# Attention steps taken between the projection units of a two-layer transformer kernel

### What is the reference?

```python
for layer in range(DEPTH):                       # DEPTH = 2
    (fox_qkv, fox_f, dsa_qkv, idx_q, idx_k, idx_w,
     c_q, c_kv, k_r, band_qkv) = jnp.split(x @ w_in[layer], IN_SPLITS, axis=-1)
    mixed = jnp.concatenate([
        _fox_group(fox_qkv, fox_f, b_forget[layer]),            # causal, with forget decay as a bias
        _dsa_group(dsa_qkv, idx_q, idx_k, idx_w, t5_rel_bias),  # keys chosen by top-k of index scores
        _mla_group(c_q, c_kv, k_r, ...),                        # latent q, k, v with rope
        _chunk_band_group(band_qkv, chunk_rel_bias[layer]),     # relative bias
    ], axis=-1)
    x = _layer_norm(ALPHA * x + mixed @ w_out[layer], ln1_g[layer], ln1_b[layer])
    ffn = _moe(x, ...)
    x = _layer_norm(ALPHA * x + ffn, ln2_g[layer], ln2_b[layer])

# index scores of the dsa group, for one chunk of queries
dots = jnp.einsum('bqhd,bsd->bqhs', iq_c, idx_k)
score = jnp.einsum('bqhs,bqh->bqs', jax.nn.relu(dots), iw_c)
score = jnp.where(s_pos < limit, score, -jnp.inf)
_, sel = lax.top_k(score, n_sel)                 # n_sel = 64
```

### What does the change do?

The units are taken in another order (fox, band, dsa instead of dsa, fox, band). A softmax step's parts now stand between units of the projection, with two banks for projection jobs instead of four. The logits are written into the tile of the probabilities. The ReLU of the index products is written back into PSUM, where DVE reads them. The low part of the mixed values is made by DVE from PSUM instead of by GpSimd, and the second copy by ACT is gone. ACT makes all high parts of `w_out`. The output projection accumulates in parts by groups of heads.

```diff
-    UNITS = [(IQ, 256), (IK, 256), (CKV, 256), (FOX + 512, 256 + NH), (DSA, 256), (DSA + 256, 256),
-             (DSA + 512, 256), (FOX, 256), (FOX + 256, 256), (BAND, 256), (BAND + 256, 256), (BAND + 512, 256)]
+    UNITS = [(IQ, 256), (IK, 256), (CKV, 256), (FOX + 512, 256 + NH), (FOX, 256), (FOX + 256, 256),
+             (BAND, 256), (BAND + 256, 256), (BAND + 512, 256), (DSA, 256), (DSA + 256, 256), (DSA + 512, 256)]
+    SPLIT = [0, 1, 2, 3, 4, 5, 6, 7, 8, 9, 12, 10, 13, 11, 14, 15]
+    JOB_BANK, PROBS_BANK, PV_BANK = 6, 2, 4
+    OUT_BANK = (6, 0)
...
                 def job(j):
-                    if j >= 4:
-                        pe.wait_ge(job_sb, done(layer, job_sb, j - 3))
-                    return ps[:, 4 + j % 4, :]
+                    if j >= 2:
+                        pe.wait_ge(job_sb, done(layer, job_sb, j - 1))
+                    return ps[:, JOB_BANK + j % 2, :]
...
-                query_key(0)
-                query_key(1)
-                rows(ps[:, 4 + 13 % 4, :], layer, 11, tiles=(1,)).then_inc(job_ps, 1)
-                for i in range(STEPS):
-                    if i + 2 < STEPS:
-                        query_key(i + 2)
-                    if i == 1:
-                        pe.wait_ge(job_sb, done(layer, job_sb, NJOBS))
-                    transpose_probs(i)
-                    if i >= 1:
-                        values(i - 1)
-                values(STEPS - 1)
-                for t in range(NT):
-                    pe.wait_ge(mixed_lo_sb, done(layer, mixed_lo_sb, 1 + max(i for i in range(STEPS) if PLAN[i][2] == t)))
-                    for u in range(NOUT):
-                        last = three(ps[:, 2 * t + u // 2, 256 * (u % 2):256 * (u % 2 + 1)], layer, NIN + u,
-                                     slice(t * P, (t + 1) * P), 0, 256, False, t == 0)
+                def out_part(t, chunks, units, first=False, final=False):
+                    for u in units:
+                        if t == 0 and first:
+                            pe.wait_ge(w_lo_ready, done(layer, w_lo_ready, 2 * SPLIT.index(NIN + u) + 2))
+                        wh, wl = high_part(NIN + u), in_slot(NIN + u, 256, raw_r)
+                        o = ps[:, OUT_BANK[t] + u // 2, 256 * (u % 2):256 * (u % 2 + 1)]
+                        for c in chunks:
+                            xh, xl = mixed_hi[:, c, t * P:(t + 1) * P], mixed_lo[:, c, t * P:(t + 1) * P]
+                            for i, (a, b) in enumerate(((xh, wh), (xl, wh), (xh, wl))):
+                                last = nc.tensor.matmul(o, a, b[:, c, :], ...)
...
+                query_key("fox", 0)
+                project_t(8, 6)
+                query_key("fox", 1)
+                transpose_probs("fox", 0)
...
+                project_t(9, 7)
+                pe.wait_ge(mla_t_sb, done(layer, mla_t_sb, 1))
+                transpose_probs("fox", 1)
+                values("fox", 0)
+                project_rows(10, 8)
+                values("fox", 1)
+                pe.wait_ge(job_sb, done(layer, job_sb, 10))
+                query_key("band", 0)
+                project_t(11, 9)
+                query_key("band", 1)
+                transpose_probs("band", 0)
+                project_t(12, 10)
+                query_key("mla", 0)
+                transpose_probs("band", 1)
+                values("band", 0)
+                project_rows(13, 11)
+                query_key("mla", 1)
+                transpose_probs("mla", 0)
+                values("band", 1)
+                pe.wait_ge(job_sb, done(layer, job_sb, 13))
+                pe.wait_ge(mixed_lo_sb, done(layer, mixed_lo_sb, plan("band", 0) + 1))
+                out_part(0, FOX_C + BAND_C, (0, 1), first=True)
+                query_key("dsa", 0)
+                values("mla", 0)
+                pe.wait_ge(job_sb, done(layer, job_sb, 14))
+                out_part(0, FOX_C + BAND_C, (2, 3), first=True)
+                transpose_probs("mla", 1)
+                query_key("dsa", 1)
+                transpose_probs("dsa", 0)
+                pe.wait_ge(mixed_lo_sb, done(layer, mixed_lo_sb, plan("mla", 0) + 1))
+                out_part(0, MLA_C, range(NOUT))
+                values("mla", 1)
+                values("dsa", 0)
+                pe.wait_ge(max_ready, done(layer, max_ready, STEPS))
+                out_part(1, FOX_C + BAND_C, (0, 1), first=True)
+                transpose_probs("dsa", 1)
+                pe.wait_ge(mixed_lo_sb, done(layer, mixed_lo_sb, plan("dsa", 0) + 1))
+                out_part(0, DSA_C, range(NOUT), final=True)
+                values("dsa", 1)
+                out_part(1, FOX_C + BAND_C, (2, 3), first=True)
+                out_part(1, MLA_C, range(NOUT))
+                pe.wait_ge(mixed_lo_sb, done(layer, mixed_lo_sb, STEPS))
+                out_part(1, DSA_C, range(NOUT), final=True)
...
+                def relus(t):
+                    act.wait_ge(idx_ps, done(layer, idx_ps, 2 - t))
+                    for r in range(4):
+                        o = ps[:, r, 0:2 * P * (t + 1)]
+                        last = nc.scalar.activation(o, o, ACT.Relu)
+                    last.then_inc(relu_sb, 1)
...
+                def mixed_low(g, t):
+                    i = plan(g, t)
+                    part = (slice(None), slice(2 * PLAN[i][1], 2 * PLAN[i][1] + 2), slice(t * P, (t + 1) * P))
+                    dve.wait_ge(mixed_hi_sb, done(layer, mixed_hi_sb, i + 1))
+                    nc.vector.tensor_tensor(mixed_lo[part], ps[:, PV_BANK + i % 2, 0:2 * P].rearrange("p (a q) -> p a q", a=2),
+                                            mixed_hi[part], ALU.subtract).then_inc(mixed_lo_sb, 1)
...
+                index_scores(1)
+                mark_top(1, 4)
...
+                biased_max("fox", 0)
+                mark_top(0, 4)
+                keep_top(0)
+                normalize("fox", 0)
+                biased_max("fox", 1)
+                normalize("fox", 1)
+                mixed_low("fox", 0)
+                mixed_low("fox", 1)
+                biased_max("band", 0)
...
+                normalize("dsa", 1)
+                mixed_low("mla", 1)
+                mixed_low("dsa", 0)
+                mixed_low("dsa", 1)
                 def shared_lo(u):
```

More of the change, by code:

```diff
@@ L472, in build, with plan, qk_out, dots_out @@
         PLAN = [(g, place, t) for g, place in GROUPS for t in range(NT)]
-        def qk_out(i, t):
+        FOX_C, DSA_C, MLA_C, BAND_C = [(2 * place, 2 * place + 1) for place in range(4)]
+        def plan(g, t):
+            return [(name, tile) for name, _, tile in PLAN].index((g, t))
+        def qk_out(t):
             wd = P * (t + 1)
-            return ps[:, 2 * (i % 2):2 * (i % 2) + 2, 0:2 * wd].rearrange("p r (h s) -> p r h s", h=2)
+            return ps[:, 0:2, 0:2 * wd].rearrange("p r (h s) -> p r h s", h=2)
+        def dots_out(t, h):
+            wd = P * (t + 1)
+            return ps[:, h % 4, (h // 4) * wd:(h // 4 + 1) * wd]
         prog = ctx.enter_context(nc.Block())
@@ L512, in _ @@
                             .then_inc(raw_loaded[slot(k)], 16)
-                sp.wait_ge(outproj_ps, done(layer, outproj_ps, 1))
+                sp.wait_ge(outproj_ps, done(layer, outproj_ps, 2))
                 sp.dma_start(sh_down[:].rearrange("p (c n) -> p c n", c=FC),
@@ L633, in _ @@
                     pool.tensor_tensor(lo, full, hi, ALU.subtract).then_inc(w_lo_ready, 1)
-                for k in range(1, NIN):
-                    split_lo(k, before=2 * (k - 1))
-                for i in range(STEPS):
[L637 to L656, removed]
+                for n, k in enumerate(SPLIT[1:]):
+                    split_lo(k, 2 * n)
                 for t in range(NT):
@@ L697, in three @@
                     if first and c % 4 == 0:
-                        pe.wait_ge(w_lo_ready, done(layer, w_lo_ready, 2 * k + c // 4 + 1))
+                        pe.wait_ge(w_lo_ready, done(layer, w_lo_ready, 2 * SPLIT.index(k) + c // 4 + 1))
                     if k == 0 and c % 2 == 0:
@@ L748, in _ @@
                 project_rows(2, 1)
+                pe.wait_ge(job_sb, done(layer, job_sb, 2))
+                index_dots(1)
                 project_rows(3, 2)
@@ L765, in _ @@
+                    last = nc.tensor.transpose(ps[0:QL - P, 5, t * P:(t + 1) * P], cq_tok[:, t, P:QL], ident[:])
                 last.then_inc(latent_ps, 1)
-                project_t(9, 7)
-                pe.wait_ge(decay_ready, done(layer, decay_ready, 1))
+                project_t(6, 4)
+                pe.wait_ge(params_loaded, (layer + 1) * 16 * PARAMS)
                 pe.wait_ge(latent_sb, done(layer, latent_sb, 1))
-                for h in range(NH):
-                    nc.tensor.matmul(ps[:, 2 + h % 2, (h // 2) * SEQ:(h // 2 + 1) * SEQ], head_rows[:, h, :], decay[:],
-                                     start=True, stop=True)
@@ L773, in _ @@
                 for t in range(NT):
[L774 to L780, removed]
```

(162 more changed lines are left out.)

308 lines of the change are left out of this document (126 added, 182 removed).

### What did one profiled run look like?

One profiled execution on the slowest core, in us unless ns is written; L12 is line 12 of the kernel. 1 busy time (PEld: TensorE's weight loads), 2 busy tenths in 40 slices (PEclk: granted clock), 3 DMA queues, 4 the chain that ended last, 5 costly groups with the idle time before them and its releaser, 6 DMA issues.

```text
span 1826.3 us, 29554 instructions
## 1 busy us (share of the span) xinstructions
PE 1722.0 (94%) x10302; PEld 1307.8 (72%) x10302; DVE 1016.3 (56%) x1425; ACT 763.6 (42%) x1028; POOL 252.4 (14%) x184
## 2 busy tenths in 40 slices
PE   7987999999999999999889789999999999999996
PEld 6876776777677777677688687667777677777774
DVE  2776455555555555555438744555555555555554
ACT  4473433343444344444244733344444444434431
POOL 6553000000000000000146620000000000000000
PEclk8998899999999999999989889999999999999998
DMA  9321688888899989888854127889999988988983
GB/s 294 119 93 47 225 333 325 330 330 333 333 336 336 336 337 334 324 320 334 292 158 126 64 70 280 325 335 336 336 338 335 331 322 330 337 320 330 331 322 115
DMA packets 136092, 509.26 MB, mean 279 GB/s; under 512 B 11589, under 2 KB 50921, under 8 KB 102761
## 3 DMA queue, kind: packets, MB, share of 16 engines
q1 hardware_dynamic: 122288, 467.77, 69.5%
q0 software_dynamic: 9792, 35.66, 6.1%
q10 hardware_dynamic: 3960, 5.17, 0.9%
HBM read 505.14 MB, written 3.41 MB: 278 GB/s over the span
## 4 chain that ended last, share of the span: by engine, by line
PE 83%; issue 5%; DVE 4%; DMA 3%; ACT 2%; POOL 2%; DVEq 1%; POOLq 0%; ACTq 0%; SPq 0%; PEldq 0%
PE ps L1016 12%; PE ps L905 11%; PE ps L990 10%; PE ps L704 9%; PE ps L882 7%; PE ps L919 7%; PE ps L883 7%; PE ps L884 7%; PE ps L1057 6%; PE ps L1031 4%; DMA raw<-in_w_exp_down_dram 2%; PE ps L912 2%; DVE o_lo L1629 1%; ACT o_hi L1339 1%; POOL raw_r L624 1%
## 5 line engine op out<-in xcount | busy, mean ns | idle before, releaser
L1601 DVE TENSOR_TENSOR raw_r<-raw,w_hi 128x2048 fp32r<-128x2048 f32 x192 | 440.0, 2292 | 397.6 <-ACT w_hi L1289 397.6
L1289 ACT CAST w_hi<-raw 128x2048 fp32r<-128x2048 f32 x192 | 365.8, 1906 | 286.6 <-DMA raw<-in_w_exp_down_dram 177.4
L882 PE MATMUL ps<-x_hi,w_hi 128*128 128x256 f32 x1088 | 311.0, 286 | 1.8 <-DVE x_lo L1527 1.8
L883 PE MATMUL ps<-x_lo,w_hi 128*128 128x256 f32 x1088 | 306.4, 282 | 0.0
L884 PE MATMUL ps<-x_hi,raw_r 128*128 128x256 f32 x1088 | 305.8, 281 | 0.0
L1016 PE MATMUL ps<-raw,xc 128*64 128x512 f32 x1024 | 233.8, 598 | 0.0
L882 PEld LDWEIGHTS ps<-x_hi,w_hi 128*128 128x128 f32 x1088 | 206.1, 189 | 31.4 <-issue 30.1
L883 PEld LDWEIGHTS ps<-x_lo,w_hi 128*128 128x128 f32 x1088 | 207.4, 191 | 1.5
L884 PEld LDWEIGHTS ps<-x_hi,raw_r 128*128 128x128 f32 x1088 | 206.2, 190 | 0.0
L667 POOL DMA_INDIRECT xg_b<-x_by_token,token_b x32 | 30.2, 943 | 1249.4 <-DVE token_c L1580 1249.4
L1016 PEld LDWEIGHTS ps<-raw,xc 128*64 128x64 f32 x1024 | 67.8, 136 | 119.4 <-issue 115.0
(11 more groups left out here) (307 smaller groups left out, 3025.2 us busy)
## 6 DMA issues: line engine op xcount, KB each, us to landing
raw<-in_w_exp_gu_dram SPq DMA_DIRECT2D x256, 1024.0 KB, 6.4
raw<-in_w_exp_down_dram SPq DMA_DIRECT2D x128, 1024.0 KB, 7.5
raw<-in_w_in_dram SPq DMA_DIRECT2D x22, 1024.0 KB, 5.7
raw<-in_w_out_dram SPq DMA_DIRECT2D x8, 1024.0 KB, 5.1
row_b<-gates_by_rank SPq DMA_DIRECT2D x30, 256.0 KB, 5.7
row_c<-gates_by_rank SPq DMA_DIRECT2D x60, 128.0 KB, 5.4
raw<-in_w_sh_gu_dram SPq DMA_DIRECT2D x4, 1024.0 KB, 5.2
row_a<-gates_by_rank SPq DMA_DIRECT2D x32, 128.0 KB, 8.1
```

Of the source, the lines that this page charges most:

```text
L882: nc.tensor.matmul(o, h, x_hi[:, c, :], start=(first and i == 0), stop=False, skip_group_check=True)
L883: nc.tensor.matmul(o, h, x_lo[:, c, :], start=False, stop=False, skip_group_check=True)
L1289: nc.scalar.copy(w_hi[CAST[j] % 3][:], raw[:, j % RING, 0:UNIT_F]).then_inc(hi_done, 1)
L1601: nc.vector.tensor_tensor(raw_r[:, s, 0:UNIT_F], raw[:, s, 0:UNIT_F], w_hi[CAST[j] % 3][:], ALU.subtract)\
```

### How long did it take before?

| | us |
|---|---|
| median of three runs | 1821.78 (1820.63 to 1823.96) |
| the profiled execution's own time | 1828.16 |
| its span in the trace | 1826.3 |
| PE busy in the span | 1722.0 (94%) |
| DVE busy | 1016.3 (56%) |
| ACT busy | 763.6 (42%) |
| GpSimd (POOL) busy | 252.4 (14%) |
| mean granted TensorE clock | 0.973 of full |

### Did it help?

About level: a run takes 0.37% less time than it did.

The changed kernel took 1815.39 us (median of 8 runs, 1813.22 to 1824.10) and the kernel before 1822.87 us (8 runs beside it). The ratio is 0.9963 with a 95% interval of 0.9947 to 0.9978: 7 us less, with 4 to 10 us inside the interval. The two profiled executions lie 14.9 us apart in span.

The account below looks back on a forecast made before the run. PE was taken to bound the kernel almost everywhere except the softmax stretch; 14 to 20 us per layer gained, less 3 to 5 us of new waits and about 5 us of late norm, was put at about 10 per layer: 1802 us, range 1785 to 1817.

Parts of the forecast that it names:

- That PE idles in the softmax stretch and that this can be filled: Between projection and output projection, eight softmax relays leave PE little to run; filling them gains 14 to 20 us per layer, lost clock included.
- That units of the projection would fill the relays: Six of eight softmax steps move between projection units, the rest between output projection parts, giving PE matmuls during each relay.
- New waits of PE of 3 to 5 us per layer: Forget-bias and first softmax steps queue on DVE behind index scores, top-k rounds and rope, with two projection banks: 3 to 5 us.
- That each queue's order decides where PE waits: In-order ACT or DVE waits also stop projection units; 6 us at eight boundaries per layer would give 1831 us; slower 0.08.
- The split of the shared expert's weights ahead of the layer norms, 5 us per layer: Split (7.25 us) on DVE precedes both layer norms; tile 1's norm starts perhaps 5 us after PE is done.
- The sum and the range: Whole kernel: net about 10 us per layer, 20 us in two layers, 1802 us, range 1785 to 1817 us.

### Why was the prediction right in direction and wrong in size?

**The main cause of the measured outcome.** The kernel became 7 us faster (ratio 0.9963) because parts of the output projection run while the last softmax steps wait for one another: with the output projection put back whole behind the softmax, the time rose from 1815.4 to 1837.3 us, above the 1822.6 us of the kernel before. It became only 7 us faster because DVE's queue between the index scores and the first softmax step makes PE wait, and splits (GpSimd making the low part of a unit's weights) lengthen that queue. With most of the split work of five units left out, the time was 1811.3 us in the change's own order. With the latents (the inputs of the mla group) also scaled ahead of the top-k rounds it was 1803.4 us, and with the latents ahead but the full splits 1820.7 us.

**That PE idles in the softmax stretch and that this can be filled: right.** I took 14 to 20 us per layer as what there was to gain. In the second layer PE was idle for 12.2 us of 152.0 us from the first projection matmul to the end of the output projection. The same matmuls kept it busy for 139.8 us before and 133.4 us after, 6.4 us less; the granted clock behind the projection was 0.83 before (1020 to 1060 us) and 1.00 after (1030.0 to 1058.2 us). Together that is 18.6 us. After the change PE is idle for 5.4 us in that range.

**That units of the projection would fill the relays, the way of a softmax step from engine to engine: wrong in part.** With the output projection whole, the last softmax values of the second layer were ready 129.8 us after the projection began, against 128.6 us before the change. The steps between units bring the end of the softmax no nearer: PE's work for the steps is then done between the units, the units end later, and three steps (I had counted two) still stand alone behind them, 21 us at a clock of 0.65. Only parts of the output projection fit into those, 14.6 us per layer ahead of the last softmax values.

**New waits of PE of 3 to 5 us per layer: this is the step that failed.** In the second layer PE's idle time after the change is 5.4 us, near the estimate. In the first it is 13.9 us, of which 8.7 us is one wait for the scaled latents. I had in mind the forget bias, the first softmax step and the two projection banks. The wait for the forget bias is gone (4.1 and 1.7 us before), the first softmax step holds PE for 3.0 us in each layer, and the trace shows no wait for a bank. What I missed is that the change puts the latents behind index scores and six top-k rounds on DVE and has PE take them earlier (their transposition came at 68.7 us before, and PE is there at 51.2 us now), and that in the first layer this queue cannot begin before 38 us, when the parameters have landed. So two layers were not twice one. In the second the terms give 18.6 us less 5.4 us of idle time and 3.5 us of late norm, the 9.7 us gained; the first gained 2.7 us. By the medians both together gained some 5 us less than these two executions show, and which layer that belongs to stays open.

**That each queue's order decides where PE waits: right, but the order alone is not the cause.** Taking the latents first removed the 8.7 us and made the first softmax step wait 6.8 and 5.8 us instead of 3.0 us. What was missing in my reasoning is GpSimd. The rope (eight small multiplications) took 5.58 us on DVE while a split ran and 1.31 us beside none; the scaling of the latents took 1.89 and 2.36 us instead of 0.32 and 0.28 us; the first division 2.73 instead of 0.69 us. The kernel before already had divisions of 1.85 to 3.14 us, which stood in the very timeline I had read. The Trainium skill, page "SBUF — State Buffer", section "SBUF: two separate sides", calls the port pair of VectorE and GpSimd "an exclusive lock, not a bandwidth split": who begins first holds it for the whole instruction. By that rule a DVE instruction with two SBUF operands waits for the end of the split half it meets, and the trace agrees: the halves take 2.4 us, and the first division, begun 0.2 us behind a half, exceeds its clear time by 2.0 us.

**The split of the shared expert's weights ahead of the layer norms, 5 us per layer: right in mechanism, 3.5 us in size.** In the second layer the output projection ended at 1058.1 us and the norm of tile 1 began at 1061.7 us. I had taken the split at its 7.25 us of before, when GpSimd worked beside it; with GpSimd idle it took 4.50 us. With a norm ahead of each split the time was 1809.6 us, about 5 us less than the change by the medians, with overlapping intervals, and the delay behind the output projection went from 9.3 to 6.2 us per layer.

**The sum and the range.** The forecast of 20 us less was too large by more than half. Its own terms, 14 to 20 us less 3 to 5 us and less 5 us, give 4 to 12 us per layer with 8 us in the middle, so 10 us per layer was more than they say. The range of 1785 to 1817 us held the time at its upper end, which is partly luck: it was not drawn with a wait like that for the latents in mind.

### What carries over to other kernels?

Before you interleave two chains, follow each in-order queue from its first late input: here a parameter load at 38 us and an order of instructions on DVE turned into the longest new wait of PE, in one of two layers only. Look for instructions of one form whose durations differ several times over, and see what GpSimd does then: such a queue has a length that depends on when it meets the splits, so moving work in it can lengthen it, as it did here when the latents were moved. Work that depends on only a part of a relay's results, as the output projection by head groups does, is the better filler: it is what made this change pay.

### What was unexpected of the hardware?

A wait of a few us can cost PE more than itself, and the same wait not always the same. In the kernel with a layer norm ahead of each split, 144 matmuls behind the first softmax division of the first layer took 18.5 us at a granted clock of 0.84, and the same matmuls took 15.8 us at 1.00 in the changed kernel; both came behind a wait of 3.0 us. Why one execution fell to the lower clock and the other not stays open; it blurs differences of 3 us per layer. The Trainium skill, page "SBUF — State Buffer", section "SBUF: two separate sides", says that a GpSimd operation locks out a two-port DVE operation as well. The scaling of the latents reads one tensor; whether it ran in such a mode no run here shows, but its times fit the rule: with most of the split work of five units left out, beside a subtraction of 0.32 us and a memset of 0.90 us per half, three of the four scalings took 0.70 to 1.16 us instead of 0.3 us.
